# Layer norm: inverse root before the first centred tile, weight column multiplied in on VectorE; state load behind the padding copy

## The chip, the cores and the metric

The kernel runs on one core of a Trainium2 chip. The metric is the device time of one execution in microseconds; the median of the runs counts. The profile is one execution of its own.

## The reference

One inference step of a trunk of two layers, over 512 prompt tokens and 8 x 4 sample tokens (544 columns in all), width 1024:

```python
def layer_norm(x, g, b):
    xf = x.astype(jnp.float32)
    mu = jnp.mean(xf, -1, keepdims=True)
    var = jnp.mean(jnp.square(xf - mu), -1, keepdims=True)
    return ((xf - mu) * lax.rsqrt(var + LN_EPS) * g + b)

def decoder_layer(x, ...):
    proj = x @ w_in                       # z, xBC, dt, q, k, v, gates
    ...                                   # conv + SSD scan (8 groups), attention, two gated branches
    mix = merged @ w_o
    x = layer_norm(DEEPNORM_ALPHA * x + mix, ln1_g, ln1_b)
    hid = jnp.square(jax.nn.relu(x @ w_up))
    x = layer_norm(DEEPNORM_ALPHA * x + hid @ w_down, ln2_g, ln2_b)
```

Two layers make four layer norms, numbered n = 0 to 3. Norms 0 and 2 stand in the middle of a layer, norm 1 at its end, norm 3 at the end of the program. Beside y the step returns keys and values, the convolution's rows and the scan states.

## The kernel before

The activations lie transposed: eight tiles k of 128 channels by 544 tokens. Every matrix product is made with a float32 number split in two rounded parts: `xhi` is the rounded value, `xlo` what is left of it, and likewise `whi` and `wlo` (`wring_parts`) for the weights. A weight unit of 128x1024 is 48 matmuls of 272 columns, three products for each of 8 tiles and two halves (L447, L448, L450). 170 units for each layer go through a ring of four slots: SyncE loads a unit (L402), ScalarE rounds it (`high`, L950), and the rest comes in one of two ways. `low` (L1812) subtracts on GpSimd. `low_added` (L1819), used in the groups and after them, lets a DMA from GpSimd's queue add the weights once more to the negated rounded part that ScalarE wrote (L953).

**A layer norm** follows a product whose eight tiles `part[:, k]` VectorE finishes one by one. TensorE sums over the channels (L514), and spreads a value per token over the partitions (`spread_tokens`, L521): first what is left of the mean into `px23`, then the inverse root into `px01`. VectorE subtracts the mean (`center`, L1289), takes the reciprocal of the root (L1337) and multiplies each tile by the spread inverse root (L1344). ScalarE then applies weight and bias, each a column of `lnp` with one value per partition, in one activation, twice: once rounded into `xhi` (L1000), once in full back into `part` (L1002). GpSimd subtracts the two into `xlo` (`x_low`, L1827). The first product behind norms 0 to 2 is `gemm_pair`: it goes tile by tile, with 8 matmuls of 272 columns on `xhi` (L494) once `xh_ready` has counted the tile, and 4 on `xlo` (L499) once `x_ready` has. In norm 1 half of these columns of weights are the 32 of dt. Behind norm 3 the tiles are stored (L413).

**The groups.** The state-space part has 8 groups in each layer. While group g is projected (six weight units), group g-1 is scanned; the scan's small matmuls stand between the projection's quarters (two tiles each) at written places. GpSimd's queue carries in each group: the load of the group's sample state of 1 MB (`load_state`, L1888) once the store of the one before has landed (`st_st`), a copy of the convolution's sample rows into `raw` with a drain behind it (`pad_states`, L1895 and L1897), the six `low_added`, small loads and stores, and the store of the new state (L1952). ScalarE's first convolution step of a group (L1103) waits for the drain (`spad_ready`), VectorE's three taps (L1553) for ScalarE. The state is needed by TensorE at quarter 11 (L809) and by VectorE later still (L1665). In the code `late` is true for groups 2 to 7 and for the scan of the last group, 7 boundaries in each layer; at 6 of them there is also a padding copy.

## Time and profile before

| | us |
|---|---|
| median of 3 runs | 2650.82 (2650.47 to 2651.29) |
| profiled execution | 2639.66 |
| its span | 2637.8 |
| TensorE busy | 2534.2 (96%) |
| VectorE busy | 1176.5 (45%) |
| ScalarE busy | 1210.8 (46%) |
| GpSimd busy | 736.4 (28%) |

The mean granted TensorE clock is 0.993 of full speed. TensorE is the busy engine; the others matter where TensorE waits for them. In the rows below PE is TensorE, DVE VectorE, ACT ScalarE, POOL GpSimd, and a q behind the name is the engine's sequencer. Stage by stage: layer 0 is up to about 1335 us, its groups from about 240 to 690 us, its norm 0 at 909 to 933 us, norm 1 at 1311 to 1335 us; layer 1 repeats it.

### The profile page before, as it was taken

The page shows a single profiled execution, that of the slowest core. Times are in us where ns is not written, and L with a number is a line of the kernel's source. Part 1 is how long each engine was busy: PE and PEld are TensorE (multiplying, and loading weights), DVE is VectorE, ACT ScalarE, POOL GpSimd, SP SyncE. Part 2 cuts the span into 40 slices and gives each one's busy share as a digit, 9 for nine tenths or more (in the row PEclk, how much of TensorE's full clock was granted, in tenths as well). Part 3 has the DMA queues.
Part 4 walks back from the last instruction along what each step waited for, and adds up shares of the span by engine and source line. Part 5 has one row for each costly group of instructions (what it writes and reads, how often), then busy time and mean ns, then how long its engine had stood idle before and what let it go on. Part 6 is the DMA issues. An engine that isn't in the chain of part 4 may idle for free.

```text
span 2637.8 us, 51790 instructions
## 1 busy us (share of the span) xinstructions
PE 2534.2 (96%) x21394; PEld 2413.1 (91%) x21408; DVE 1176.5 (45%) x1907; ACT 1210.8 (46%) x1746; POOL 736.4 (28%) x563
## 2 busy tenths in 40 slices
PE   7989999999999899999999899999999999999997
PEld 7967999999999899999899589989999998999997
DVE  4453677777411721021354437777763136310214
ACT  3253676776533342132242537677765324422322
POOL 4312111111112353333353131111111124433331
PEclk9999999999999999999999999999999999999998
DMA  4235467767776222222222256767677751222221
GB/s 144 81 125 218 115 192 205 179 183 200 171 166 152 73 80 88 88 88 88 80 90 80 109 226 156 200 169 191 183 188 175 171 135 61 91 88 88 87 89 66
DMA packets 87521, 353.43 MB, mean 134 GB/s; under 512 B 10800, under 2 KB 10864, under 8 KB 80928
## 3 DMA queue, kind: packets, MB, share of 16 engines
q0 software_dynamic: 36064, 167.93, 25.7%
q1 hardware_dynamic: 51264, 182.74, 21.8%
q8 instruction: 145, 2.38, 0.4%
q14 instruction: 48, 0.39, 0.1%
HBM read 321.55 MB, written 29.07 MB: 133 GB/s over the span
## 4 chain that ended last, share of the span: by engine, by line
PE 78%; DVE 8%; ACT 5%; DMA 3%; issue 3%; ACTq 1%; DVEq 1%; POOL 1%; SPq 0%; POOLq 0%
PE acc L447 21%; PE acc L448 21%; PE acc L450 21%; DVE region L1553 2%; PE px L801 1%; PE px L813 1%; DVE region L1665 1%; DVE region L1671 1%; PE acc L494 1%; PE acc L899 1%; DMA out_stout<-region 1%; PE px L661 1%; PE px L741 1%; PE px L701 1%; DVE region L1660 1%
## 5 line engine op out<-in xcount | busy, mean ns | idle before, releaser
L447 PE MATMUL acc<-xhi,whi 128*128 128x272 f32 x3552 | 988.7, 296 | 7.5 <-DMA wring_parts<-in_wst 3.9
L448 PE MATMUL acc<-xlo,whi 128*128 128x272 f32 x3552 | 958.1, 288 | 0.0
L450 PE MATMUL acc<-xhi,wring_parts 128*128 128x272 f32 x3552 | 736.3, 288 | 0.0
L950 ACT ACTIVATE whi<-wring 128x1024 fp32r<-128x1024 f32 x340 | 358.7, 1055 | 774.9 <-DMA wring<-in_wst 739.5
L447 PEld LDWEIGHTS acc<-xhi,whi 128*128 128x128 f32 x3552 | 669.0, 188 | 30.8 <-issue 26.3
L1812 POOL TENSOR_TENSOR wring_parts<-wring,whi 128x1024 fp32r<-128x1024 f32 x198 | 478.8, 2420 | 723.0 <-ACT whi L950 709.3
L448 PEld LDWEIGHTS acc<-xlo,whi 128*128 128x128 f32 x3552 | 668.8, 188 | 2.7
L450 PEld LDWEIGHTS acc<-xhi,wring_parts 128*128 128x128 f32 x3552 | 555.4, 188 | 0.0
L447 PE MATMUL acc<-region_parts,whi 128*128 128x272 f32 x1792 | 483.3, 289 | 0.0
L448 PE MATMUL acc<-big_parts,whi 128*128 128x272 f32 x1536 | 413.1, 288 | 0.0
L450 PE MATMUL acc<-region_parts,wring_parts 128*128 128x272 f32 x1792 | 370.8, 288 | 0.0
L447 PEld LDWEIGHTS acc<-region_parts,whi 128*128 128x128 f32 x1792 | 336.5, 188 | 1.1 <-issue 0.9
L1819 POOL DMA_DIRECT2D wring_parts<-in_wst x142 | 123.7, 900 | 638.8 <-ACT wring_parts L953 555.9
L448 PEld LDWEIGHTS acc<-big_parts,whi 128*128 128x128 f32 x1536 | 289.5, 188 | 0.2
L450 PEld LDWEIGHTS acc<-region_parts,wring_parts 128*128 128x128 f32 x1792 | 282.1, 188 | 0.0
L1553 DVE SCALAR_TENSOR_TENSOR region<-region,par 128x600 f32<-128x600 f32 x192 | 169.5, 883 | 54.8 <-ACT region L1103 44.9
L1775 DVE TENSOR_TENSOR region<-region 128x544 f32<-128x544 f32 x64 | 49.5, 773 | 277.4 <-ACT region_parts L1248 277.4
L963 ACT ACTIVATE region<-acc 128x544 f32<-128x544 f32 x172 | 106.4, 619 | 121.3 <-PE acc L450 117.8
L953 ACT ACTIVATE wring_parts<-whi 128x1024 fp32r<-128x1024 f32 x142 | 150.5, 1060 | 9.6
L1745 DVE TENSOR_TENSOR region<-acc,region 128x544 f32<-128x544 f32 x16 | 11.6, 725 | 241.5 <-PE acc L450 241.5
L1575 DVE TENSOR_TENSOR region<-px,tokm 128x256 f32<-128x256 f32 x160 | 60.5, 420 | 109.3 <-PE px L783 107.0
L1117 ACT ACTIVATE region<-region,tokm 128x128 f32<-128x128 f32 (+1 forms) x320 | 96.3, 371 | 2.4 <-DVE region L1617 0.9
(235 smaller groups left out, 2769.1 us busy)
## 6 DMA issues: line engine op xcount, KB each, us to landing
wring<-in_wst SPq DMA_DIRECT2D x340, 512.0 KB, 3.6
wring_parts<-in_wst POOLq DMA_DIRECT2D x142, 512.0 KB, 6.7
region<-scratch_ac POOLq DMA_DIRECT2D x16, 1088.0 KB, 8.3
region<-in_st POOLq DMA_DIRECT2D x16, 1024.0 KB, 6.4
out_stout<-region POOLq DMA_DIRECT2D x16, 1024.0 KB, 7.6
big<-in_kc POOLq DMA_DIRECT2D x16, 768.0 KB, 6.6
big<-in_vc POOLq DMA_DIRECT2D x16, 768.0 KB, 7.9
out_kv<-region POOLq DMA_DIRECT2D x2, 3264.0 KB, 10.4
```

The lines of the kernel that those rows point to most:

```text
L447: nc.tensor.matmul(o, w_hi_, hi, start=first, stop=False)
L448: nc.tensor.matmul(o, w_hi_, lo, start=False, stop=False)
L450: mm = nc.tensor.matmul(out[:, 512 * h:512 * h + HT], w_lo_, parts(h)[0], start=False, stop=last)
L950: hi = nc.scalar.activation(whi[:, slot, :], whole[:, slot, :], ACT.Copy)
L953: hi = nc.scalar.activation(wlo[:, slot, :], whi[:, slot, :].bitcast(F32), ACT.Copy, scale=-1.0)
L963: nc.scalar.activation(halves(out), two(acc[b]), func, **kw).then_inc(acc_free[b], 1)
L1117: nc.scalar.activation(seg[0:n, k % 2, hh, 0:n], acb[0:n, hh, k * CHUNK:k * CHUNK + n], ACT.Relu, bias=tokm[0:n, k, 1, head:head + 1], sca ...
L1553: nc.vector.scalar_tensor_tensor(v, raw[:, q, tap:tap + CONVW], par[:, g, 4 * q + tap:4 * q + tap + 1], v, ALU.mult, ALU.add)
L1575: nc.vector.tensor_tensor(out.rearrange("p (h d) -> p h d", h=HG), xt, bc(tokm[:, k, j, gs * HG:(gs + 1) * HG], HD), ALU.mult)
L1775: nc.vector.tensor_tensor(v, v, v, ALU.mult)
L1812: pool.tensor_tensor(wlo[:, slot, :], whole[:, slot, :], whi[:, slot, :].bitcast(F32), ALU.subtract)\
L1819: pool.dma_start(wlo[:, slot, :], row(A["wst"], L * UNITS + u, "u p n -> (u p) n").bitcast(F32R), accum_op=ALU.add).then_inc(w_added[slot] ...
```

## The change

In `layer_norm` VectorE takes the reciprocal first and then centres tile 0 alone; the other seven tiles are centred one by one behind the multiplications, where before tiles 1 to 3 were centred before the inverse root was waited for. The multiplication takes the weight's column along (`scalar_tensor_tensor`), and ScalarE adds only the bias. `xh_ready` is now counted when `xhi` is written, and a new semaphore `normed` when `part` is. The eighth `xlo` is made by VectorE instead of GpSimd; in norm 1 it is made from the unbiased tile and the bias, so ScalarE's eighth activation into `part` goes. In the groups the padding copy, its drain and the first `low_added` stand ahead of the wait for `st_st` and the state's load.

```diff
-                sp.wait_ge(xh_ready, 16 * DEPTH + k + 1)
+                sp.wait_ge(normed, rows_normed(2 * DEPTH - 1) + k + 1)
...
-                        nc.scalar.activation(xhi[:, k, :], part[:, k, :], ACT.Identity, bias=bias, scale=gain)
-                        act.drain()
-                    nc.scalar.activation(part[:, k, :], part[:, k, :], ACT.Identity, bias=bias, scale=gain)\
-                      .then_inc(xh_ready, 1)
+                        nc.scalar.activation(xhi[:, k, :], part[:, k, :], ACT.Identity, bias=bias)
+                        act.drain().then_inc(xh_ready, 1)
+                    if last or n % 2 == 0 or k < KT - 1:
+                        nc.scalar.activation(part[:, k, :], part[:, k, :], ACT.Identity, bias=bias).then_inc(normed, 1)
...
-                dve.wait_ge(ln_mb, n + 1)
-                center(0)
                 dve.wait_ge(ln_sd, n + 1)
                 nc.vector.reciprocal(rstd_q, rstd_q)
                 dve.drain().then_inc(ln_rstd, 1)
-                for k in range(1, KT // 2):
-                    center(k)
+                dve.wait_ge(ln_mb, n + 1)
+                center(0)
                 dve.wait_ge(ln_rb, n + 1)
                 for k in range(KT):
                     v = halves(part[:, k, :])
-                    nc.vector.tensor_tensor(v, v, two(px01), ALU.mult).then_inc(ln_n, 1)
-                    if k + KT // 2 < KT:
-                        center(k + KT // 2)
+                    gain = lnp[:, col + k:col + k + 1]
+                    nc.vector.scalar_tensor_tensor(v, v, gain, two(px01), ALU.mult, ALU.mult).then_inc(ln_n, 1)
+                    if k + 1 < KT:
+                        center(k + 1)
+                if n < 2 * DEPTH - 1:
+                    k = KT - 1
+                    dve.wait_ge(xh_ready, 8 * (n + 1) + k + 1)
+                    if n % 2 == 0:
+                        dve.wait_ge(normed, rows_normed(n) + k + 1)
+                    dve.wait_ge(x_ready, 8 * (n + 1) + k)
+                    if n % 2 == 0:
+                        low = nc.vector.tensor_tensor(xlo[:, k, :], part[:, k, :], xhi[:, k, :].bitcast(F32),
+                                                      ALU.subtract)
+                    else:
+                        low = nc.vector.scalar_tensor_tensor(xlo[:, k, :], part[:, k, :], lnp[:, col + 8 + k:col + 9 + k],
+                                                             xhi[:, k, :].bitcast(F32), ALU.add, ALU.subtract)
+                    low.then_inc(x_ready, 1)
...
-                for k in range(KT):
-                    pool.wait_ge(xh_ready, 8 * n + k + 1)
+                for k in range(KT - 1):
+                    pool.wait_ge(normed, rows_normed(n - 1) + k + 1)
...
-                    if late:
-                        hold(pool, st_st, 16 * s)
-                        load_state(gs, s)
                     if projects:
                         pad_states(g)
                     if not projects:
                         u = U_MRG
                     if u - 1 + AHEAD in ADDED:
                         low_added(L, u - 1 + AHEAD)
+                    if late:
+                        hold(pool, st_st, 16 * s)
+                        load_state(gs, s)
```

VectorE's queue in norm 0 before, from the shift of the mean on:

```order
L1329 TENSOR_TENSOR region<-region 128x136 [waits ln_mean]
L1332 SCALAR_TENSOR_TENSOR region<-px,region 128x136 [waits ln_qsum]
L1289 TENSOR_TENSOR region<-region,px 128x544 [waits ln_mb]
L1337 RECIPROCAL region<-region 128x136 [waits ln_sd]
L1289 TENSOR_TENSOR region<-region,px 128x544 x3
L1344 TENSOR_TENSOR region<-region,px 128x544 [waits ln_rb]
L1289 TENSOR_TENSOR region<-region,px 128x544
L1344 TENSOR_TENSOR region<-region,px 128x544
```

The same place now (L1340 is the reciprocal, L1294 `center`, L1348 the multiplication):

```order
L1334 TENSOR_TENSOR region<-region 128x136 [waits ln_mean]
L1337 SCALAR_TENSOR_TENSOR region<-px,region 128x136 [waits ln_qsum]
L1340 RECIPROCAL region<-region 128x136 [waits ln_sd]
L1294 TENSOR_TENSOR region<-region,px 128x544 [waits ln_mb]
L1348 SCALAR_TENSOR_TENSOR region<-region,lnp,px 128x544 [waits ln_rb]
L1294 TENSOR_TENSOR region<-region,px 128x544
L1348 SCALAR_TENSOR_TENSOR region<-region,lnp,px 128x544
```

The reciprocal moved ahead of the first `center`, and three `center` moved from ahead of the first multiplication to behind it.

GpSimd's queue at the first of the `late` boundaries before, from the store of the state on:

```order
L1952 DMA out_stout<-region 128x2048 [waits ns_add]
L1888 DMA region<-in_st 128x2048 [waits st_st]
L1895 COPY region<-cst 128x4x8x3 [waits conv_done]
L1819 DMA wring_parts<-in_wst 128x1024 [waits w_hi0]
L1819 DMA wring_parts<-in_wst 128x1024 [waits w_hi1]
L1819 DMA wring_parts<-in_wst 128x1024 [waits w_hi2]
```

And now (L1969 is the store, L1912 the copy, L1836 `low_added`, L1905 the load of the state):

```order
L1969 DMA out_stout<-region 128x2048 [waits ns_add]
L1912 COPY region<-cst 128x4x8x3 [waits conv_done]
L1836 DMA wring_parts<-in_wst 128x1024 [waits w_hi0]
L1905 DMA region<-in_st 128x2048 [waits st_st]
L1836 DMA wring_parts<-in_wst 128x1024 [waits w_hi1]
L1836 DMA wring_parts<-in_wst 128x1024 [waits w_hi2]
```

The load of the state moved behind the copy and behind one `low_added`; the drain that follows the copy moved with it and is not a row of its own here.

## Rows read from the trace of the kernel before

**Rows 1.** Waits of PE over the whole span: total, times, longest, in us.
```profile
PE acc L494 <- ACT region L1002: 10.6, 3, 3.9
PE acc L447 <- DMA wring_parts<-in_wst: 3.9, 3, 2.2
```
**Rows 2.** Timeline of norm 0: start, duration, engine, line, count, [idle <- releaser].
```profile
911.39 0.41 ACT L993 ACTIVATE region<-region,eps 128x136 f32<-128x136 f32 x1 [0.90 <-DVE region L1332]
912.15 0.72 DVE L1289 TENSOR_TENSOR region<-region,px 128x544 f32<-128x544 f32 x1 [0.79 <-PE px L521]
912.95 1.00 DVE L1337 RECIPROCAL region<-region 128x136 f32<-128x136 f32 x1
914.04 1.19 PE L521 MATMUL px<-region,ident 128*128 128x136 f32 x8 [1.93 <-DVEq L1338]
914.08 2.31 DVE L1289 TENSOR_TENSOR region<-region,px 128x544 f32<-128x544 f32 x3
916.46 0.72 DVE L1344 TENSOR_TENSOR region<-region,px 128x544 f32<-128x544 f32 x1
917.22 0.84 ACT L1000 ACTIVATE xhi<-region,lnp 128x544 fp32r<-128x544 f32 x1 [4.47 <-DVE region L1344]
918.13 0.84 ACT L1002 ACTIVATE region<-region,lnp 128x544 f32<-128x544 f32 x1
919.04 1.35 POOL L1827 TENSOR_TENSOR xlo<-region,xhi 128x544 fp32r<-128x544 f32 x1 [3.87 <-ACT region L1002]
919.11 0.79 PE L494 MATMUL acc<-xhi,whi 128*128 128x272 f32 x2 [3.88 <-ACT region L1002]
...
932.57 0.66 PE L499 MATMUL acc<-xlo,whi 128*128 128x272 f32 x4
```
**Rows 3.** VectorE and ScalarE instructions by line: duration in ns, min/median/max.
```profile
L1680 DVE SCALAR_TENSOR_TENSOR big<-region,par,px x32: 773/778/783, 316.1 to 1984.3; 128x544 f32<-128x544 f32 x32
L1224 ACT ACTIVATE region_parts<-big x32: 640/643/661, 681.6 to 1999.0; 128x544 fp32r<-128x544 f32 x32
```
**Rows 4.** Windows in norm 0: length, busy us of five engines, PEclk, DMA.
```profile
916.00:917.00 1.00, 0.00 (x0) 0.00 (x0) 0.93 (x2) 0.00 (x0) 0.00 (x0) 0.68 0.00 0
919.00:923.00 4.00, 3.89 (x17) 3.92 (x18) 3.78 (x7) 3.84 (x5) 3.38 (x3) 0.50 0.00 0
```
**Rows 5.** Timeline of norm 1, GpSimd.
```profile
1315.54 4.67 POOL L1812 TENSOR_TENSOR wring_parts<-wring,whi 128x1024 fp32r<-128x1024 f32 x2 [3.67 <-ACT whi L950]
```
**Rows 6.** Timeline of norm 3, VectorE.
```profile
2625.51 0.72 DVE L1344 TENSOR_TENSOR region<-region,px 128x544 f32<-128x544 f32 x1
...
2631.21 2.61 DVE L1344 TENSOR_TENSOR region<-region,px 128x544 f32<-128x544 f32 x4
```
**Rows 7.** Timeline of GpSimd at the boundary of 533 us.
```profile
532.73 0.56 POOL L1952 DMA_DIRECT2D out_stout<-region  x1 [2.15 <-DVE region L1671]
540.93 0.55 POOL L1888 DMA_DIRECT2D region<-in_st  x1 [7.63 <-DMA out_stout<-region]
549.58 1.76 POOL L1819 DMA_DIRECT2D wring_parts<-in_wst  x2 [7.82 <-issue]
```
**Rows 8.** The drain behind the padding copy, by its line: ns.
```profile
L1897 POOLq DRAIN  x16: 551/6365/8003, 198.6 to 1899.6; - x16
```
**Rows 9.** The chain of waits at that boundary: start, us, what.
```profile
549.58 5.14 DMA wring_parts<-in_wst
554.86 0.36 PE acc L447
559.96 1.00 PE px L809 x16
```
**Rows 10.** Loads of the state, L1888, all 16: us from issue to landing.
```profile
DMA to landing us min/median/max: 5.1/6.4/12.4
```
**Rows 11.** GpSimd and VectorE at the start of the program, timeline.
```profile
13.88 2.35 POOL L1812 TENSOR_TENSOR wring_parts<-wring,whi 128x1024 fp32r<-128x1024 f32 x1 [10.14 <-ACT whi L950]
14.14 2.37 DVE L1367 TENSOR_TENSOR wdt_parts<-wdt,wdt_hi 128x256 fp32r<-128x256 f32 x1 [12.61 <-ACT wdt_hi L1008]
```

More of the change, by code:

```diff
@@ L111, with rows_normed @@
 ROPE_LAST_AT, V0_AT, TABLES_AT, V1_AT, V_SAMPLE_AT = (16, 2), (16, 3), (16, 4), (17, 1), (17, 3)
+def rows_normed(n):
+    return KT * n - n // 2
 def unit(L, u, rounds=0):
@@ L328, in build @@
         x_ld = [sem(f"x_ld{k}") for k in range(KT)]
-        xh_ready, x_ready = sem("xh_ready"), sem("x_ready")
+        xh_ready, x_ready, normed = sem("xh_ready"), sem("x_ready"), sem("normed")
         wdt_ld, wdt_split = sem("wdt_ld"), sem("wdt_split")
@@ L997, in layer_norm @@
                     act.wait_ge(ln_n, 8 * n + k + 1)
-                    gain, bias = lnp[:, col + k:col + k + 1], lnp[:, col + 8 + k:col + 9 + k]
+                    bias = lnp[:, col + 8 + k:col + 9 + k]
                     if not last:
-                        nc.scalar.activation(xhi[:, k, :], part[:, k, :], ACT.Identity, bias=bias, scale=gain)
-                        act.drain()
-                    nc.scalar.activation(part[:, k, :], part[:, k, :], ACT.Identity, bias=bias, scale=gain)\
-                      .then_inc(xh_ready, 1)
+                        nc.scalar.activation(xhi[:, k, :], part[:, k, :], ACT.Identity, bias=bias)
+                        act.drain().then_inc(xh_ready, 1)
+                    if last or n % 2 == 0 or k < KT - 1:
+                        nc.scalar.activation(part[:, k, :], part[:, k, :], ACT.Identity, bias=bias).then_inc(normed, 1)
             def dt_high(L):
@@ L1325, in norm_steps, with layer_norm @@
                     dve.sem_inc(ln_d, 1)
-            def layer_norm(n):
+            def layer_norm(n, col):
                 dve.wait_ge(ln_mean, n + 1)
@@ L1767, in _ @@
                         carry(m + ROUGH)
-                layer_norm(2 * L)
+                layer_norm(2 * L, 0)
                 for f in range(2):
@@ L1794, in _ @@
                     norm_steps(2 * L + 1, m, add_down)
-                layer_norm(2 * L + 1)
+                layer_norm(2 * L + 1, 16)
         @block.gpsimd
```

## The prediction

> **What bounds the kernel now.** TensorE is busy for 96% of the span, so only what shortens or lengthens its waits can move the time. I read first the list of its waits over the whole span [rows 1]. Two entries belong to the change: its first product behind norms 0 to 2 waits 10.6 us in three waits for ScalarE's biased tile, and its weight units wait 3.9 us in three waits for a weight DMA. Then I read the timeline of norm 0, where the waits are made [rows 2], the durations of the instruction forms that come and go [rows 3], and the clock [rows 4]. Last come GpSimd's queue at a group's boundary [rows 7, 8] and the chain there [rows 9].
>
> In [rows 2] the reader is to see a chain: root (ends 911.80), a centring, the reciprocal (912.95), the spread (914.04 to 915.23), three centrings, the first multiplication (916.46), `xhi` (917.22), the tile in full (918.13), TensorE (919.11). The reciprocal began 1.15 us after the root was there, since a centring stood ahead of it. The multiplication began 1.23 us after the spread had ended, since three centrings did. TensorE began 1.05 us after `xhi` was complete (918.06), since the count stood behind the second activation.
>
> **Norms 0 to 2, the start.** The reciprocal starts at 911.87 instead of 912.95: 1.08 us earlier, and so does the spread, 912.96 to 914.15. The one centring that is left ahead of the multiplication (0.72, from 912.95) ends at 913.7, so the spread decides: the first multiplication starts at 914.2 instead of 916.46. As `scalar_tensor_tensor` with a column operand on a PSUM source it costs 0.778 us [rows 3] instead of 0.72, so `xhi` starts at 915.02 instead of 917.22.
>
> ScalarE's activation had two column operands and took 0.83 us; with none the same shape takes 0.643 [rows 3]. One column should cost about half the difference, 0.73; the ends are 0.64 and 0.83. The Trainium skill (ScalarE: Activation LUTs, on the ACTIVATE instruction's cost) gives about 93 ns for each column operand; the two rows differ by twice that, and by its figure the sum would be the same.
>
> `xhi` is then complete at 915.75, the count costs the 0.07 of the drain and the 0.14 that TensorE took after 918.97, and TensorE starts at 915.95 instead of 919.11: 3.16 us earlier.
>
> **Norms 0 to 2, the end.** What counts is when TensorE ends its 96 matmuls. Before, it went from 919.11 to 932.57 plus 0.5 (four matmuls of 0.125), 13.96 us. At full clock 96 x 0.125 are 12.0 us; the other 1.96 are the half clock, 0.50 from 919 to 923 [rows 4]. It was bound by itself, not by `xlo`. After the change the first `xlo` is there at 915.02 + 0.73 + 0.08 + 0.73 + 0.07 + 1.36 = 917.99, while the 8 matmuls on `xhi` end at 917.8 at half clock (8 x 0.23): a wait of 0.2. So the product ends at 915.95 + 13.96 + 0.2 = 930.1 instead of 933.07: 2.95 us gained.
>
> Do the other engines keep up with TensorE's 1.50 us for a tile? VectorE: a multiplication and a centring were 1.43 us apart (916.46 and on), now 0.06 more: 1.49. ScalarE: two activations, 1.65 before, 1.46 with one column each. GpSimd 1.36. They do, barely. With no saving on ScalarE it would be 1.65: the seventh `xlo` at 915.02 + 6 x 1.65 + 3.18 = 928.1, and 2.0 us of TensorE behind it, which is 930.1 again. The early eighth `xlo` on VectorE (0.72 against 1.36, and no wait behind GpSimd's seventh) thus only keeps the tail clear; I cost it at nothing.
>
> Norm 2 has the same order: 2.95. In norm 1 GpSimd is busy with two weight units until 1315.54 + 4.67 = 1320.21 [rows 5]. Its times lie some 402.3 us behind norm 0's (by the same offset its first `xlo` would start at 1318.9), so the first `xlo` is ready at 1321.6, where norm 0's pattern has 1320.3. That is 1.3 lost if the half clock goes by TensorE's work, 0.6 if it goes by the time since its start; I take 0.95, and so 2.0. Sum of the three: 7.9 us. Ends: 2.5 for norms 0 and 2 if the half clock lasts a microsecond longer, and 4.0 if it never falls (8 matmuls to 917.0, a wait to 918.05, then 11 us to 929.05); 1.6 and 2.8 for norm 1.
>
> **Norm 3.** Here all is VectorE. Its 16 operations of 0.72 were back to back, the centrings filling the wait for the spread. Now after the spread (offset from norm 0 1709.05, so 2623.3) come 8 multiplications and 7 centrings: 7 x 1.49 + 0.78, to 2634.5. Before, the last ended at 2631.21 + 2.61 = 2633.82 [rows 6]. That is 0.7 later, less 0.1 for the last activation: 0.6 lost. If the spread runs at half clock it is 1.6.
>
> **The groups.** At the boundary of 533 us [rows 7] GpSimd stores the state at 532.73, waits 7.63 for it, loads the next state at 540.93, copies the pads and issues the next weight DMA only at 549.58. The wait in between, 7.82 us, has no semaphore behind it; it is the drain, which took 0.55 us once, 6.4 in the median and 8.0 at most [rows 8]. Its median is that of the state's landing, 6.4 [rows 10]: the drain lasts until the DMA in front of it has landed. The weight landed at 549.58 + 5.14 = 554.72, and TensorE began on it at 554.86 [rows 9]; that is one of the three waits in [rows 1].
>
> After the change the drain stands behind the store, which has to be waited for anyway: both end at about 540.4. The weight DMA goes out at 540.5, 9.1 us earlier, and the state's load at 541.4, 0.5 to 1 us later. The next weight's DMA follows at about 542 instead of 550. So the three waits go: 3.9 us. If the drain doesn't wait for a store, the weight goes out at about 533.6 and the sum is the same. Queued behind the state's later load are only DMAs that are earlier than before. The state is wanted at 559.96 [rows 9] and lands by 541.9 + 12.4 = 554.3 at the worst landing seen. Bounds: 0 and 3.9 by this execution.
>
> **Sum.** 7.9 + 3.9 - 0.6 = 11.2 us of the profiled execution's 2639.66, to 2628.5. The median is 11.2 us above that execution; nothing in the trace says where, so I subtract the same: 2650.82 - 11.2 = 2639.6. Its own range is 2636.5 to 2642.5.
>
> **Rivals.**
>
> *The groups give nothing (12%).* Nine of twelve padded boundaries show no wait; if the three are paid elsewhere, as TensorE's next wait in the group, only 7.9 - 0.6 = 7.3 remain: 2643.5.
>
> *The clock stays up (12%).* The idle stretches around the spread shrink, from 1.9 and 3.9 us to 0.85 and 1.8. The clock fell between 916 and 917 in norm 0 [rows 4], when TensorE had done little since 909. Without the fall the gains are 4.0, 2.8 and 4.0: 10.8 + 3.9 - 0.6 = 14.1, so 2636.7. Against it: between 914.15 and 918 TensorE still has only 8 matmuls. The Trainium skill (TensorE: Matmul & The Clock Gate, Part 1) says that the transition's place shifts from run to run with where the work lands; by that either case can come in any norm. No run here shows it yet.
>
> *The timed executions have more weight waits than the profiled one (7%).* If part of the 11.2 us lies at the nine other boundaries, 0.9 us at each is another 8: 2631.6.
>
> *The eighth `xlo` collides (4%).* At the start a VectorE operation of 256 columns with two SBUF inputs took 2.37 us beside GpSimd's subtraction, and ended 0.28 after it [rows 11]. The new eighth `xlo` has two SBUF inputs as well. If GpSimd begins a weight unit just ahead of it, VectorE waits up to 2.3 us in each of three norms: 11.2 - 6.9 = 4.3, so 2646.5. Against it: GpSimd's next unit needs ScalarE's rounding (1.04 us), which stands behind the last tile. The Trainium skill (SBUF — State Buffer, on the shared port pair) says that whichever starts first holds the pair and the other blocks fully; the trace agrees.
>
> *Slower (4%): the state's load.* It now shares the DMA engines with two weight DMAs from its start. It decides from a landing of 559.96 - 541.9 = 18 us on; 12.4 was the worst. For a loss of over 5.3 us it must undo 11.2 as well: 16.5 over 14 loads, 1.2 us at each, a landing of 19.3 everywhere: 2656.1.
>
> *The change doesn't do what it says (1%).* `xh_ready` counted early could bring nothing, as TensorE must have `xlo` too; by the sum above it does wait 0.2 us for it, so this is in the forecast.
>
> **Chances.** Forecast 60%, the rivals as above. The range takes in all but the slower case and the collision: 2631.5 to 2645.5. Within 0.2%, 5.3 us, is about what a measurement of this kernel can't tell from no change: the collision case and the lower edge of the first rival. Faster 88%, same 8%, slower 4%.
>
> **What would show it.** In the profile after: TensorE's waits for ScalarE in front of the product 1.8 us each instead of 3.5; the first `xhi` 2.2 us and the product's end 2.9 us earlier (2.0 in norm 1) against the last matmul ahead of the norm; `xhi` activations of 0.73 us and multiplications of 0.78; VectorE's last multiplication of norm 3 0.7 us later; the drain still 7 us long but GpSimd's first weight DMA within 1 us of the store's landing; no wait of L447's kind for a weight DMA. It is wrong if TensorE waits for `xlo` in the middle of the product, if the activations stay at 0.83, or if a new wait for the state appears at the quarter that uses it.

## The result, and the profile after

| | before | after |
|---|---|---|
| median, us | 2651.06 (2645.42 to 2654.91, 6 runs) | 2635.91 (2634.60 to 2636.82, 6 runs) |
| profiled execution | 2639.66 | 2634.63 |
| its span | 2637.8 | 2632.6 |
| ratio of the medians | | 0.9942, interval 0.9929 to 0.9955 |

The kernel is faster by 15.1 us, where 11.2 were forecast. The time lies inside the range, 3.7 us below the forecast. But the two profiled executions differ by only 5.0 us. So there are two results to explain: a profile that gained less than half of the 11.2, and a median that gained more.

First the profile, from the same views as before. TensorE's waits that answer to [rows 1], with total, times and longest in us:

```profile
PE acc L504 <- POOL xlo L1844: 4.0, 3, 2.2
PE acc L499 <- ACTq L1006: 5.3, 3, 1.8
PE px L526 <- DVEq L1341: 3.2, 4, 0.8
```

The last line is the wait of the spread for the reciprocal, in all four norms. In the list of before it is

```profile
PE px L521 <- DVEq L1338: 7.7, 4, 1.9
```

The wait for `xhi` is half of the 10.6 us that it was, and the spread's wait fell by 4.5. A new wait for `xlo` takes back 4.0 of these 9.8 us. The wait for a weight DMA is gone: the list has no such entry.

Norm 0 after, the timeline (start, duration, engine, line, count, [idle, releaser]); its sum over the channels begins at 909.77, that of before at 909.48:

```profile
909.77 1.51 PE L519 MATMUL px<-region,ones 128*32 128x136 f32 x40 [1.03 <-DVEq L1330]
...
913.21 1.19 PE L526 MATMUL px<-region,ident 128*128 128x136 f32 x8 [0.81 <-DVEq L1341]
...
914.44 0.78 DVE L1348 SCALAR_TENSOR_TENSOR region<-region,lnp,px 128x544 f32<-128x544 f32 x1 [0.47 <-PE px L526]
915.25 0.75 ACT L1005 ACTIVATE xhi<-region,lnp 128x544 fp32r<-128x544 f32 x1 [2.22 <-DVE region L1348]
916.10 0.75 ACT L1008 ACTIVATE region<-region,lnp 128x544 f32<-128x544 f32 x1
916.17 0.49 PE L499 MATMUL acc<-xhi,whi 128*128 128x272 f32 x2 [1.77 <-ACTq L1006]
916.93 1.35 POOL L1844 TENSOR_TENSOR xlo<-region,xhi 128x544 fp32r<-128x544 f32 x1 [1.47 <-ACT region L1008]
918.33 1.28 PE L504 MATMUL acc<-xlo,whi 128*128 128x272 f32 x4 [0.92 <-POOL xlo L1844]
...
927.71 0.73 DVE L1358 TENSOR_TENSOR xlo<-region,xhi 128x544 fp32r<-128x544 f32 x1 [2.07 <-ACT region L1008]
930.51 0.66 PE L504 MATMUL acc<-xlo,whi 128*128 128x272 f32 x4
```

Counted from the sum, the product begins at 6.40 instead of 9.63 us, 3.23 earlier; the last group of matmuls begins at 20.74 instead of 23.09, 2.35 earlier. The other 0.88 went into TensorE's wait of 0.92 for the first `xlo` (918.33 in the timeline). Why there is such a wait, the clock shows, windows as in [rows 4]:

```profile
916.00:918.00 2.00, 1.24 (x8) 1.05 (x8) 1.93 (x3) 1.80 (x4) 1.07 (x1) 1.00 0.00 0
918.00:919.00 1.00, 0.67 (x3) 0.67 (x4) 0.93 (x3) 1.00 (x2) 0.85 (x2) 0.67 0.00 0
919.00:922.00 3.00, 3.00 (x16) 3.00 (x16) 2.85 (x5) 2.79 (x4) 2.71 (x3) 0.54 0.00 0
922.00:923.00 1.00, 1.00 (x11) 1.00 (x10) 1.00 (x2) 0.91 (x2) 0.86 (x2) 1.00 0.00 0
```

The eight matmuls on the first `xhi` ran at the full 2.4 GHz and were done by 917.4. The `xlo` was ready at 918.28, as computed (917.99 plus the 0.29 that this execution is later). TensorE therefore waited 0.92 instead of 0.2. The clock fell to 1.2 GHz behind that wait, and the half clock then lay on the product as before: without the wait the 96 matmuls took 13.92 us from 916.17 on, for 13.96 before.

This is one of two patterns. In run 12 below, a profile of the same kernel, the clock was at 1.2 GHz already when the product began, the eight matmuls outlasted the making of `xlo`, and TensorE's list has a wait for `xlo` in norm 1 alone:

```profile
PE acc L504 <- POOL xlo L1844: 1.6, 1, 1.6
```

The last matmuls of norm 0 began there 19.71 us behind the sum.

Norm 1 after, GpSimd and TensorE:

```profile
1313.45 4.69 POOL L1829 TENSOR_TENSOR wring_parts<-wring,whi 128x1024 fp32r<-128x1024 f32 x2 [3.68 <-ACT whi L955]
1318.10 9.24 POOL L1844 TENSOR_TENSOR xlo<-region,xhi 128x544 fp32r<-128x544 f32 x7
1319.49 0.66 PE L504 MATMUL acc<-xlo,wdt_hi 128*32 128x272 f32 x2 [2.15 <-POOL xlo L1844]
```

Here the two weight units of [rows 5] stand ahead of the first `xlo`, and TensorE waits 2.15 us for it. The first matmul of the next product, before and then after:

```profile
1336.82 0.36 PE L447 MATMUL acc<-xhi,whi 128*128 128x272 f32 x1 [1.19 <-issue]
1334.13 0.36 PE L452 MATMUL acc<-xhi,whi 128*128 128x272 f32 x1 [1.19 <-issue]
```

Counted from norm 1's sum (1311.83 and 1309.78) that is 24.99 and 24.35 us: the norm gained 0.64 in this pair.

The durations by line that answer to [rows 3, 8, 10] (ns, minimum/median/maximum; the last row is the load of the state, us from issue to landing):

```profile
L1348 DVE SCALAR_TENSOR_TENSOR region<-region,lnp,px x32: 779/780/782, 914.4 to 2628.6; 128x544 f32<-128x544 f32 x32
L1005 ACT ACTIVATE xhi<-region,lnp x24: 730/737/752, 915.3 to 2229.4; 128x544 fp32r<-128x544 f32 x24
L1914 POOLq DRAIN  x16: 549/7925/9547, 198.4 to 1889.5; - x16
...
DMA to landing us min/median/max: 8.4/9.4/13.2
```

And GpSimd's queue at the boundary of [rows 7], 1.5 us later in this execution:

```profile
534.20 0.56 POOL L1969 DMA_DIRECT2D out_stout<-region  x1 [2.15 <-DVE region L1688]
534.76 0.30 POOL L1912 COPY region<-cst 128x96 f32<-128x96 f32 x1
542.77 0.84 POOL L1836 DMA_DIRECT2D wring_parts<-in_wst  x1 [7.72 <-issue]
543.42 0.76 POOL L1905 DMA_DIRECT2D region<-in_st  x1
543.96 1.08 POOL L1836 DMA_DIRECT2D wring_parts<-in_wst  x1
```

From the issue of the store to that of the weight DMA are 8.57 us, where before there were 16.85 (549.58 - 532.73).

**The ledger of the two profiled executions.** The span cut at the stores of the state and at the norms' sums, in us; the last column is worked out from the prediction, with its 3.9 us of weight waits put where they stood in the trace of before (0.99 at 555 us, 2.9 at 1757 and 1809 us):

| from, to | before | after | difference | forecast |
|---|---|---|---|---|
| start, first store of layer 0 | 326.33 | 328.06 | +1.7 | 0 |
| first to last store, layer 0 | 358.15 | 356.70 | -1.45 | -1.0 |
| norm 0 to norm 1 | 402.35 | 400.01 | -2.34 | -2.95 |
| norm 1 to first store of layer 1 | 318.68 | 321.98 | +3.30 | -2.0 |
| first to last store, layer 1 | 360.15 | 356.65 | -3.50 | -2.9 |
| norm 2 to norm 3 | 402.85 | 400.11 | -2.74 | -2.95 |
| norm 3 to the end | 19.27 | 19.06 | -0.21 | +0.6 |

The two stretches that are left out, last store to norm, are equal to 0.02. What the change touches gave 10.2 us in all but one stretch (1.45 + 2.34 + 3.50 + 2.74 + 0.21), for 9.2 forecast there. Two stretches lost 5.0, the first with no edit in it. The second, behind norm 1, begins with the product that gained and goes on with attention. Two windows there, after and then before:

```profile
1455.00:1460.00 5.00, 3.78 (x16) 1.98 (x18) 2.45 (x5) 4.59 (x7) 0.09 (x1) 0.77 0.99 410
...
1565.00:1570.00 5.00, 3.62 (x20) 2.18 (x22) 0.80 (x2) 4.42 (x9) 2.01 (x1) 0.69 0.45 150
```

```profile
1455.00:1460.00 5.00, 3.53 (x27) 2.14 (x25) 2.84 (x5) 2.45 (x5) 3.23 (x5) 1.00 0.79 267
...
1565.00:1570.00 5.00, 3.44 (x34) 2.19 (x32) 0.79 (x2) 4.85 (x9) 1.48 (x1) 1.00 0.51 199
```

In these two the granted clock was 0.77 and 0.69 after, and 1.00 before. Attention's code is the same in both, so the first question was whether this belongs to the change.

### The profile page after: what moved, and what is told of

Its sections match the earlier page's. It is cut to its first block, busy times and chain, and to the rows that moved or that the text cites. A ratio compares the mean times of both kernels' runs of the same rounds, so it can differ in the third digit from the quotient of the medians.

```text
span 2632.6 us, 51792 instructions
## 1 busy us (share of the span) xinstructions
PE 2536.1 (96%) x21394; PEld 2413.6 (92%) x21408; DVE 1171.7 (45%) x1910; ACT 1208.2 (46%) x1745; POOL 731.8 (28%) x560
## 4 chain that ended last, share of the span: by engine, by line
PE 82%; DVE 7%; ACT 5%; DMA 2%; issue 2%; DVEq 1%; ACTq 1%; POOL 1%; SPq 0%; POOLq 0%
PE acc L452 22%; PE acc L453 22%; PE acc L455 22%; PE px L806 2%; DVE region L1570 2%; PE px L818 2%; PE acc L499 1%; DVE region L1682 1%; DVE region L1688 1%; PE acc L904 1%; PE px L746 1%; PE px L666 1%; PE px L782 1%; PE px L484 1%; PE px L706 1%
## 5 line engine op out<-in xcount | busy, mean ns | idle before, releaser
L1836 POOL DMA_DIRECT2D wring_parts<-in_wst x142 | 125.2, 881 | 703.8 <-ACT wring_parts L958 601.7
L958 ACT ACTIVATE wring_parts<-whi 128x1024 fp32r<-128x1024 f32 x142 | 150.7, 1061 | 10.2 <-issue 0.7
L1762 DVE TENSOR_TENSOR region<-acc,region 128x544 f32<-128x544 f32 x16 | 11.6, 725 | 240.9 <-PE acc L455 240.9
```

What stands on the lines that cost most here:

```text
L958: hi = nc.scalar.activation(wlo[:, slot, :], whi[:, slot, :].bitcast(F32), ACT.Copy, scale=-1.0)
L1836: pool.dma_start(wlo[:, slot, :], row(A["wst"], L * UNITS + u, "u p n -> (u p) n").bitcast(F32R), accum_op=ALU.add).then_inc(w_added[slot] ...
```

## The experiments

For the excess of the timed gain over the forecast there is one theory and two rivals. The theory (A): in the timed executions the old order of the groups costs more weight waits than in the profiled one. The first rival: the norm's part is worth more in timed executions. The second: the runs of before were slow by chance. Kernel n is the kernel of run n. All ratios are to the kernel before on the same chip (runs 1 to 4 on one, 5 to 8 on another, 9 to 12 on a third). Its medians in the three sets of runs were 2650.0 (21 runs), 2652.8 (7) and 2653.3 (16).

**1. The kernel before once more.** No edit.

> The kernel before, unchanged, profiled once more. Known: its first profile was 2639.7 us, its timed runs 2645.4 to 2654.9; in the first profile TensorE's half clock costs 15.5 us in all and weight DMAs cost 3.9 us at three group boundaries. Theory A (what is missing in the first profile is weight waits at the group boundaries): this profile shows over 8 us of TensorE waiting for L1819's DMA, and the span is longer by as much. Theory B (it is the clock): the weight waits stay near 4 us and the half-clock stretches in the attention and the groups add 5 to 10 us. Time 2651 by either.

Measured: 2649.85 (2642.62 to 2654.46, 10 runs), ratio 0.9995 (0.9981 to 1.0008). Its profiled execution took 2642.62, again the fastest of its runs. TensorE's weight waits in it, to be held against the 3.9 in 3 of [rows 1]:

```profile
PE acc L447 <- DMA wring_parts<-in_wst: 5.7, 5, 1.4
```

That is neither the 8 us that A expected of this profile nor the 4 of B. Its group stretches took 359.79 and 360.47 us. The number and place of these waits thus change from one execution to the next.

**2. The groups alone**, in the kernel before:

```diff
-                    if late:
-                        hold(pool, st_st, 16 * s)
-                        load_state(gs, s)
                     if projects:
                         pad_states(g)
...
                         low_added(L, u - 1 + AHEAD)
+                    if late:
+                        hold(pool, st_st, 16 * s)
+                        load_state(gs, s)
```

> Only the padding copy, its drain and one weight DMA go ahead of the state's load; the norms are as before. Theory A: the waits at the boundaries are worth more in timed runs than the 3.9 us of the first profile, so 2651 - 7 = 2644 or lower, with a smaller spread from run to run. Theory B: 3.9 us, 2647. In the profile no wait of TensorE for a weight DMA by either.

Measured: 2638.93 (2638.09 to 2643.99, 6 runs), ratio 0.9962 (0.9946 to 0.9977): 11 us less (6 to 14 by the interval). Its group stretches are 356.66 and 356.63, and no wait for a weight DMA is left.

**3. The norm alone**: the changed kernel with the groups in their old order (the diff of 2 undone).

> Only the norms are changed; GpSimd's order in the groups is as before. Working from the changed kernel's trace: 2.35 + 2.0 + 2.7 us in norms 0 to 2 and 0.2 in norm 3, 7.2 us. Theory A: 2651 - 7 = 2644, with the weight waits and the spread of the kernel before. Theory B: the same gain plus what the clock gives or takes, 2640 to 2646.

Measured: 2645.42 (2637.67 to 2651.10, 10 runs), ratio 0.9982 (0.9967 to 0.9998): 4.6 us less (0.5 to 8.7 by the interval). It keeps the weight waits:

```profile
PE acc L452 <- DMA wring_parts<-in_wst: 6.4, 5, 2.5
```

Its group stretches took 358.08 and 363.29 us. Against the 713.3 of both layers together in run 2, the three profiles with the old order thus lost 5.0 (before), 7.0 (run 1) and 8.1 us (this one) in the groups. The waits fell at three boundaries in the first and at five in each of the others, and not at the same five.

11 and 4.6 add up to 15.6, and the whole change gave 15.1. The groups bring about 11, and 3.9 lies outside the interval. That part of the theory is shown. That the 11 are all weight waits is not: no profile holds more than 8.1 us. The first rival falls: the norms would have to bring 11.2 (15.1 - 3.9), and bring at most 8.7. (Whether they bring less than the 7.3 forecast, these runs can't tell.) The second falls by run 1, which repeats the median of before.

**4. The last norm in its old order**, in the changed kernel: in norm 3 four tiles are centred ahead of the first multiplication.

```diff
                 center(0)
+                ahead = 4 if n == 2 * DEPTH - 1 else 1
+                for k in range(1, ahead):
+                    center(k)
...
-                    if k + 1 < KT:
-                        center(k + 1)
+                    if k + ahead < KT:
+                        center(k + ahead)
```

> The changed kernel, but in norm 3 tiles 1 to 3 are centred ahead of the wait for the inverse root, as before. VectorE waits 0.47 us for the spread there and then runs 15 operations back to back; filled by a centring (0.72, of which three stand ahead) the end should come 0.4 us earlier. If three centrings (2.2 us) outlast the spread (ends 1.9 us after the reciprocal's end, centring 0 takes 0.75 of it), the first multiplication comes later but the last one not: still 0.4. Time 2635.5, not to be told from 2635.9 by the clock on the wall; the trace decides by the distance from the last token sum to the end of the span, 19.06 us in the changed kernel.

Measured: 2633.40 (2632.04 to 2634.20, 4 runs), ratio 0.9933 (0.9913 to 0.9953). In its profile the end, from norm 3's sum on, takes 18.83 us for 19.06. The kernels with the new order in norm 3 and the same multiplication (after, 3, 7, 8, 12) take 19.06 to 19.41, and run 11, which has this edit too, takes 18.89. So some 0.2 us are seen in the profiles; the median can't tell them.

Then the parts of the norm, each against the changed kernel.

**5. The order alone**: kernel 2 with only VectorE's order changed (reciprocal first, one tile centred ahead). The weight's column stays with ScalarE, the count stands behind the second activation, and the eighth `xlo` is GpSimd's.

> The groups in their new order and of the norm's edits only VectorE's order: reciprocal first, tile 0 centred, then multiplication and centring in turn. The weight column stays on ScalarE, the count stays behind the second activation, GpSimd makes all eight xlo. Theory A (the start decides): the first xhi comes 2.2 us earlier, so TensorE starts 2.2 earlier, and ScalarE's 1.65 us for a tile holds the end back: 1.5 to 2 us in norms 0 and 2 against e2's 402.1 and 403.0 from sum to sum, so about 400.5. Theory B (TensorE's half clock decides, and shifts with the start): under 1 us. Time by A 2638.9 - 4.5 = 2634.5, by B 2637.

Measured: 2633.96 (2630.09 to 2634.28, 4 runs), ratio 0.9928 (0.9904 to 0.9953). Norm 0 in its profile, where the sum began at 909.54:

```profile
916.87 0.49 PE L494 MATMUL acc<-xhi,whi 128*128 128x272 f32 x2 [2.69 <-ACT region L1002]
...
930.22 0.66 PE L499 MATMUL acc<-xlo,whi 128*128 128x272 f32 x4
```

The product begins 7.33 us behind the sum, 0.93 later than in the changed kernel. Its last matmuls come at 20.68, no later than there (20.74). From norm 0 to norm 1 it takes 400.02 us, from norm 2 to norm 3 400.19. The order alone gives the norms' whole gain, as far as these profiles can tell.

**6. The weight's column back on ScalarE.** With it ScalarE's eighth activation into `part` is back in norm 1, and VectorE makes the eighth `xlo` there as in the other norms; all else as changed. The main lines:

```diff
-                        nc.scalar.activation(xhi[:, k, :], part[:, k, :], ACT.Identity, bias=bias)
+                        nc.scalar.activation(xhi[:, k, :], part[:, k, :], ACT.Identity, bias=bias, scale=gain)
...
-                    nc.vector.scalar_tensor_tensor(v, v, gain, two(px01), ALU.mult, ALU.mult).then_inc(ln_n, 1)
+                    nc.vector.tensor_tensor(v, v, two(px01), ALU.mult).then_inc(ln_n, 1)
```

> The changed kernel with the weight's column back on ScalarE: multiplication 0.72 instead of 0.78, activations 0.83 instead of 0.74. Theory A (TensorE sets the pace at 1.50 us a tile): ScalarE's 1.65 for a tile makes the last xlo 1.1 us later than in the changed kernel, TensorE had 0.9 of slack behind its half clock: 0 to 0.7 us in each of three norms, 400.0 becomes 400.0 to 400.7. Theory B (ScalarE's two columns are what mattered): 1.3 us or more in each. Time by A 2636 to 2637.5, by B 2640.

Measured: 2633.54 (2632.37 to 2634.83, 4 runs), ratio 0.9933 (0.9910 to 0.9956). The product begins 6.43 behind the sum, and its last matmuls at 21.09 (6.40 and 20.74 as changed). In norm 2, where the clock fell behind the first `xlo` as in the changed kernel's profile, they come at 20.75.

**7. The count late**: `xh_ready` is counted behind the second activation.

```diff
                         nc.scalar.activation(xhi[:, k, :], part[:, k, :], ACT.Identity, bias=bias)
-                        act.drain().then_inc(xh_ready, 1)
+                        act.drain()
...
+                    if not last:
+                        act.drain().then_inc(xh_ready, 1)
```

> The changed kernel with xh_ready counted behind the second activation, as before. TensorE's first 8 matmuls then start 0.9 us later (at about 917.1 instead of 916.2) and end at 918.1 at full clock, where the first xlo is ready at 918.3. Theory A (xlo holds the first tile, the early count buys nothing): 400.0 from sum to sum stays 400.0 to 400.2. Theory B (the early count is a third of the gain): 400.9. Time by A 2636, by B 2638.5.

Measured: 2634.26 (2629.23 to 2636.11, 4 runs), ratio 0.9928 (0.9902 to 0.9953). The sum began at 910.54:

```profile
917.77 0.79 PE L499 MATMUL acc<-xhi,whi 128*128 128x272 f32 x2 [2.60 <-ACTq L1010]
...
931.80 0.66 PE L504 MATMUL acc<-xlo,whi 128*128 128x272 f32 x4
```

The start is 0.83 later than with the early count (7.23 for 6.40), the last matmuls 0.52 (21.26 for 20.74). But here the clock fell ahead of the product, there behind it. The profiles with the early count in which it fell ahead as well (norm 0 of 4, 6 and 8, both norms of 12) have 20.96 to 21.09 and once 19.71. Against four of these five it is 0.1 to 0.3 later.

**8. The eighth `xlo` on GpSimd**, all else as changed; ScalarE's eighth activation into `part` is back in norm 1.

> The changed kernel with the eighth xlo made by GpSimd again and all eight tiles biased. In the changed kernel the eighth xlo is ready at 928.4 and TensorE uses it at 930.5; GpSimd's would be ready at about 929.1. Both theories: no change in norms 0 and 2 (400.0). In norm 1, where GpSimd is behind by 1.2 us, its eighth is ready at 1328.7, TensorE wants it at about 1330: no change either. If there is a loss it is in the layer's start behind norm 1, where GpSimd's queue goes on 0.5 us later. Time 2636.

Measured: 2634.87 (2632.57 to 2636.19, 4 runs), ratio 0.9938 (0.9914 to 0.9962). From norm 0 to norm 1 it takes 400.36 us, from norm 2 to norm 3 399.78, for 400.01 and 400.11 as changed.

Runs 5 to 8 say the same: none of the three pieces beside the order can be told from nothing in the timed runs (ratios of 0.9928 to 0.9938, for 0.9925 in run 12).

**9. Only the padding copy and its drain ahead** of the state's load, in the kernel before; the first `low_added` stays behind the load.

> The kernel before; in the groups only the padding copy and its drain go ahead of the state's load, the weight DMA stays behind the load. Theory A (the drain lasts until the DMA ahead of it has landed): the drain now runs beside the wait for the store, the load goes out at once behind it and the weight DMA 0.6 us later instead of 8: the whole gain of e2, 2639, and no weight waits of TensorE. Theory B (the weight DMA must go ahead of the load, since the load holds the DMA engines): the weight DMA lands late beside the load and waits stay: 2645 or more.

Measured: 2640.19 (2637.64 to 2642.97, 7 runs), ratio 0.9948 (0.9928 to 0.9968), 13.1 us less than before. The groups take 356.64 and 356.83, and no wait for a weight DMA is left. Its queue at the same boundary:

```profile
533.31 0.56 POOL L1952 DMA_DIRECT2D out_stout<-region  x1 [2.16 <-DVE region L1671]
533.87 0.30 POOL L1895 COPY region<-cst 128x96 f32<-128x96 f32 x1
541.96 0.55 POOL L1888 DMA_DIRECT2D region<-in_st  x1 [7.79 <-issue]
542.49 1.80 POOL L1819 DMA_DIRECT2D wring_parts<-in_wst  x2
```

The weight DMA goes out 9.18 us after the store. The drain has moved to where the landing of the store has to be waited for anyway, and that alone gives no less than run 2's order (the intervals of 9 and 2 overlap); whether state or weight goes first behind it makes no difference that shows.

**10. The first weight ahead of everything**, in the kernel before; the state's load, the copy and its drain keep their order behind it.

> The kernel before; in the groups the first weight DMA goes ahead of the state's load, the copy and the drain stay behind it. The first weight then lands 15 us earlier than before, at once behind the store; the second still goes out behind the drain, 8 us after the load, and ScalarE still waits 3 to 5 us for the drain. Theory A (only the first weight was late): 2639, no waits. Theory B (ScalarE's wait for the drain costs TensorE too, or the second weight becomes the late one): waits of L447 for a weight DMA remain and 2642 to 2648.

Measured: 2641.72 (2636.11 to 2642.63, 6 runs), ratio 0.9951 (0.9930 to 0.9971). The queue, and then the waits of all engines that grew:

```profile
538.07 0.84 POOL L1819 DMA_DIRECT2D wring_parts<-in_wst  x1 [2.98 <-ACT wring_parts L953]
542.90 0.55 POOL L1888 DMA_DIRECT2D region<-in_st  x1 [3.98 <-DMA out_stout<-region]
543.44 0.30 POOL L1895 COPY region<-cst 128x96 f32<-128x96 f32 x1
552.18 0.84 POOL L1819 DMA_DIRECT2D wring_parts<-in_wst  x1 [8.44 <-issue]
...
ACT region L1103 <- POOLq L1897: 60.3, 12, 6.0
PE px L837 <- ACT region L1142: 6.9, 16, 1.0
PE px L777 <- DVE region L1671: 5.3, 14, 0.8
```

The drain still stands between the first weight and the second, and ScalarE's first convolution step waits 60.3 us for it (41.4 in the profile of before). Yet TensorE has no wait for a weight DMA. It pays 0.8 and 0.6 us more in two waits for ScalarE and VectorE (6.1 and 4.7 in kernel 2), and layer 1's groups take 358.38 us, of which 1.7 are lost at a single boundary. Of A the missing weight waits came, of B the cost of ScalarE's wait. So the late first weight was what cost most of the time: 11.6 us came with it alone, for 13.1 in run 9.

**11. A better version?** Kernel 4, and of the three weight units that GpSimd took ahead of `xlo` in norm 1 one goes right behind it and one ahead of a memset in the next layer. The lines beside kernel 4's:

```diff
-                    for u in range(AHEAD):
-                        low(L + 1, u)
+                    low(L + 1, 0)
                     x_low(2 * L + 2)
+                    low(L + 1, 1)
...
+                if L > 0:
+                    low(L, 2)
                 pool.memset(qzs, 0.0)
```

> The changed kernel with e4's norm 3 (three centrings ahead) and, in norm 1, GpSimd's subtractions for units 1 and 2 of the next layer put behind xlo (unit 1 right behind it, unit 2 behind the layer's loads, ahead of the drain). TensorE's wait for the first xlo in norm 1 falls from 2.2 to about 0.9 us and the half clock with it: 1 to 1.5 us, and 0.2 in norm 3. Theory A: 1.2 to 1.7 us below the changed kernel in the same call. Theory B (unit 1 or 3 comes late in the layer's start): new waits of L452 for L1829, no gain or a loss.

Measured: 2631.45 (2629.09 to 2634.51, 6 runs), ratio 0.9916 (0.9895 to 0.9937). Norm 1 in its profile:

```profile
1316.41 1.34 POOL L1847 TENSOR_TENSOR xlo<-region,xhi 128x544 fp32r<-128x544 f32 x1 [6.99 <-ACT region L1008]
1317.80 0.66 PE L504 MATMUL acc<-xlo,wdt_hi 128*32 128x272 f32 x2 [0.99 <-POOL xlo L1847]
```

The wait for `xlo` falls from 2.15 to 0.99, and a new one of 0.6 for a weight unit appears. The next product's first matmul comes 22.35 us behind norm 1's sum, 2.0 us earlier than in the changed kernel (24.35) and 1.0 earlier than in any other profile. The median is 2.8 us below the next run's, but the two overlap: norm 1's gain is seen in the profile, the gain in time is likely and not shown.

**12. The changed kernel once more.** No edit.

> The changed kernel again, as the mark for e11 and for e5 to e8: 2635.9 as before, with a spread of 2 to 3 us from run to run. In the profile the groups take 356.65 us in each layer and sum to sum is 400.0.

Measured: 2634.23 (2632.04 to 2636.14, 6 runs), ratio 0.9925 (0.9904 to 0.9946). It repeats the result (19 us below before on this chip; the intervals of the two ratios overlap). From norm 0 to norm 1 it takes 398.98 us and from norm 2 to norm 3 400.31, so 400.0 isn't kept to better than a microsecond. The stretch behind norm 1 takes 317.02 us in its profile, where the same kernel's other profile has 321.98.

**The stretches of all profiles.** Attention's code is the same in every kernel, and the product behind norm 1 is of one of two kinds. Stretches in us:

| | norm 0 to 1 | norm 1 to first store of layer 1 | norm 2 to 3 |
|---|---|---|---|
| old norm (before, 1, 2, 9, 10), median | 402.09 | 320.8 | 402.85 |
| its range | 402.00 to 403.09 | 318.68 to 322.08 | 401.92 to 403.00 |
| new norm (after, 3 to 8, 12), median | 400.23 | 319.8 | 400.09 |
| its range | 398.98 to 401.16 | 317.02 to 321.98 | 399.78 to 400.55 |

The middle column answers the question of the ledger. Within each kind the stretch varies by 3.4 to 5 us, so the 3.3 that this one pair of profiles lost there can't be told from chance. Run 12 is the same kernel as after, and takes 5 us less. Behind the first 25 us of that stretch the granted clock was 0.98 in after and 1.00 in before and in run 12.

By the medians the norms' stretches give 1.9, 1.0 and 2.8, but the 1.0 is smaller than that scatter. Norm 1 is better read up to the next product's first matmul, which leaves attention out. From the sum to there it is 24.55 to 25.48 us with the old norm (median 24.67) and 23.39 to 24.57 with the new (median 24.42): about 0.25 us gained. With that the norms give 4.9 us, near the 4.6 of run 3.

**Clock and waits apart, in the timed runs.** Each timed run comes with its span and its mean granted clock. Over 44 runs of the kernel before, the span falls by 2.7 us for each 0.001 of clock (correlation -0.70), and 0.001 of 2640 us is 2.6. So for kernels with the same norm, runs at one clock show what waits alone do. Spans at a mean clock of 0.991, rounded to 1 us:

| kernel | groups | norm | runs | span |
|---|---|---|---|---|
| before | old | old | 15 | median 2651 (2642 to 2656) |
| 1 | old | old | 5 | median 2648 (2645 to 2653) |
| 3 | old | new | 3 | 2645, 2648, 2649 |
| 10 | first weight ahead | old | 3 | 2639, 2641, 2641 |
| 9 | drain ahead | old | 4 | 2636, 2636, 2637, 2638 |
| 2 | new | old | 3 | 2636, 2636, 2636 |
| after | new | new | 3 | 2634, 2634, 2634 |

The order of the groups takes away 12 to 15 us at equal clock, and most of the spread. As the other work is the same, this should be time in which TensorE waits; the profiles show 5.0 to 8.1 us of it. The norm can't be read from this table: the kernels with the new norm run at a higher mean clock (0.9918 to 0.9937, for 0.9903 to 0.9908 with the old), so a part of what it does is taken out by comparing at one clock. The profiled execution of before, with a clock of 0.993 against a mean of 0.9907, was lucky in both. Of the 13.2 us between its span of 2637.8 and the median span of 2651.0 the clock explains an estimated 0.0023 x 2638 = 6.1, give or take 1.3 for the rounding of the clock. The other 7 would be waits that its trace doesn't hold, about what the groups gave beyond the profile.

## Why the prediction was right, and where it was off

**Start of the product: right.** Forecast 3.16 us earlier, measured 3.23 in norm 0. Multiplication 0.778 forecast, 0.780 measured; activation 0.73 and 0.737. The two column operands of before cost 0.827 - 0.643 = 0.184, the one that went 0.090. By the Trainium skill (ScalarE: Activation LUTs, What ACT_TABLE_LOAD costs) a column operand costs about 93 ns, and the trace agrees.

**End of the product: the step that assumed the same clock pattern was off by 0.6 us for norm 0.** The eight matmuls were costed at half clock, 1.84 us, which hid the first `xlo` but for 0.2. In this profile they ran at full clock and ended early, and the wait was 0.92. The clock fell behind that wait, not ahead of it. The gain was 2.35 for 2.95, and 1.9 by the medians of all profiles.

Both patterns occur. Of norms 0 and 2 in the six profiles with the early count (after, 3, 4, 6, 8, 12) the clock fell behind the product's start in seven, with a wait of 0.92 to 1.02 and the last matmuls 20.55 to 21.80 us behind the sum. In five it fell ahead, as forecast, without such a wait, and the last matmuls came at 19.71 to 21.09. With the old norm they came at 22.60 to 23.89. So the forecast's pattern was possible and not what decided: the best of all, 3.4 us earlier than before, was one of the five. The rival in which the clock doesn't fall would have given 4.0; in each of the twelve it fell. Its argument misread one point: TensorE had done much since 909: it was busy for 2.52 of the 3 us up to 912 (the sums and the first spread).

A start brought forward by the count alone buys little: run 7 started 0.83 later and its end was 0.1 to 0.3 later where the clock fell alike, run 5 started 0.93 later and lost nothing. The cost at nothing for the eighth `xlo` agrees with run 8, and the remark that ScalarE's saving doesn't matter for the end with run 6. The collision of the eighth `xlo` with GpSimd didn't come: it took 0.73 us in norms 0 and 2 and 0.78 in norm 1.

**Norm 1: the direction right, the size not.** The wait behind the two weight units was seen, and 0.95 taken for it. It is 2.15 in the profile (1.61 in run 12, 1.37 in run 3), and the gain up to the next product is 0.64 us in this pair and about 0.25 by the medians, for 2.0. So this is the norms' term that was furthest off. Run 11 shows it from the other side: with the units out of the way the wait is 0.99, and the next product begins 2.0 us earlier.

**Norm 3: the sign was wrong.** Forecast 0.6 later. VectorE's last multiplication does end later, 15.87 us behind the sum instead of 15.29: 0.58, for 0.7. But ScalarE, before, had a queue: its last four activations came back to back and ended 1.17 behind the last multiplication (VectorE's were 0.65 apart, ScalarE's 0.76). Now each activation ends 0.79 behind its multiplication. ScalarE thus ends 16.66 behind the sum for 16.46, 0.2 later, and from its end to that of the span are 2.4 us for 2.8. The step took the activation's shortening of 0.1 and left the queue and the stores behind it out. Against the same kernel in the old order (run 4) the new order costs 0.23, about a third of the forecast. Why the end of the span follows ScalarE's last activation 0.4 us sooner is not shown.

**Groups: the mechanism right, the size from one profile.** The drain behind the copy lasts until the DMA in front of it has landed: median 6.4 with the state's load ahead of it ([rows 8, 10]), 7.9 now with the store, 0.55 with nothing. It holds one by one: at the twelve padded boundaries of before the drain took 0.3 to 0.4 us more than the landing of the very load ahead of it (7.6 and 8.00 at 541 us, 5.1 and 5.41 at 1638 us). In run 9 it was moved and everything else left, and the whole gain came. The weight goes out 8.3 us earlier for 9.1 forecast, and the state's load lands in 9.4 us (13.2 at most), far from the 18 from which it would decide. In the profile the groups gave 4.95 us for 3.9. In the timed runs they gave 11. The likely reason is that the kernel's usual execution has more of these waits than the profiled one; the profiles of runs 1 and 3, with 7.0 and 8.1 us, go that way. This is the rival with 7%, whose other 8 us were 0.9 at each of nine boundaries; the timed runs gave 7 beyond the 3.9. The rival in which the groups give nothing falls by run 2. That it didn't bring the time to that rival's 2631.6 is the norms' doing, which gave 4.6 for 7.3. Two terms of the sum were thus wrong in opposite directions, 7 too little and, by the medians, 3 too much, and the forecast was 3.7 us off. That it came so near, inside the range, is in part luck.

**Not in the sum.** The profiled execution of before was the lowest of its runs by 5.8 us. That the distance of 11.2 to the median would stay was the weak step: it is 1.3 us after.

Open: whether the 7 us are weight waits to the last, and at which boundaries they lie in a usual execution. Both profiled executions of before were the fastest of their runs; the 8.1 us of run 3 come nearest.

## What to carry to other kernels

Here a drain on GpSimd's queue lasted until the DMA issued ahead of it had landed. It is worth looking for such a drain, and putting it where that landing must be waited for anyway, and first in the queue what the busy engine needs next. Where the median lies well above the profiled execution and the runs spread, as here (2650 and 2640), the waits in one profile may be too few. Runs compared at equal clock can then separate waits from the clock, if the kernels have the same work around the half clock. When a start is brought forward, look at once which operand is second: here the early count moved the start by 0.8 us and the end by 0.1 to 0.3. And read a gain over a short stretch that ends before the next source of scatter: norm 1's 1.0 us over 320 us were 0.25 over 25.

## What was not expected of the hardware

- The granted clock fell in other places in different profiles of the same code. Behind norm 1 the same kernel took 321.98 and 317.02 us. The Trainium skill (TensorE: Matmul & The Clock Gate, Part 1) calls it run-variable, and the trace agrees; 5 us are 0.2% of this span.
- The state's load took 9.4 us in the median with weight DMAs issued right ahead of it and behind it, 7.9 in run 9 with them only behind it, and 6.4 before, with none of GpSimd's right beside it ([rows 10]).
- In norm 0 the clock of the same kernel fell at 918 us in one profile, behind the product's first eight matmuls, and ahead of the product in the other (run 12). The product's last matmuls began 20.74 and 19.71 us behind the sum: 1 us between two executions of one program.
